# One level of Strassen's scheme in the feed-forward of a float32 decoder layer, with an out-projection computed by rows

**Profile.** One profiled execution on the slowest core, in us unless ns is written; L12 is line 12 of the kernel. 1 busy time (PEld: TensorE's weight loads), 2 busy tenths in 40 slices (PEclk: granted clock), 3 DMA queues, 4 the chain that ended last, 5 costly groups with the idle time before them and its releaser, 6 DMA issues.

```text
span 2247.2 us, 25284 instructions
## 1 busy us (share of the span) xinstructions
PE 2191.1 (98%) x10231; PEld 1795.4 (80%) x10231; DVE 969.8 (43%) x1622; ACT 712.6 (32%) x1082; POOL 146.8 (7%) x116
## 2 busy tenths in 40 slices
PE   8999999998799999999999999999999999999998
PEld 6888767777488888888888888888888888888887
DVE  6623676776823353323334332333423234242253
ACT  5222566666713262212122221212222121222223
POOL 3000011121200000000000000000000000000000
PEclk9999999999999999999999999999999999999999
DMA  8770311221152222332222232222332222233221
GB/s 320 224 211 24 89 45 55 62 60 27 66 197 94 94 94 94 99 107 94 93 93 93 98 106 95 93 93 93 95 107 96 93 93 93 96 106 97 94 94 75
DMA packets 126453, 227.72 MB, mean 101 GB/s; under 512 B 6384, under 2 KB 28976, under 8 KB 126256
## 3 DMA queue, kind: packets, MB, share of 16 engines
q1 hardware_dynamic: 124048, 222.58, 30.5%
q10 hardware_dynamic: 2336, 4.20, 0.5%
HBM read 207.89 MB, written 18.87 MB: 101 GB/s over the span
## 4 chain that ended last, share of the span: by engine, by line
PE 94%; ACT 2%; DVE 2%; issue 1%; DMA 0%; ACTq 0%; DVEq 0%
PE bank L1553 26%; PE bank L1554 26%; PE bank L1555 26%; PE bank L1719 3%; PE bank L1823 2%; PE bank L1827 2%; PE bank L1825 2%; PE bank L1793 2%; PE bank L1920 2%; PE bank L1751 2%; PE bank L1604 1%; ACT raw L904 0%; ACT w_lo L827 0%; PE bank L1699 0%; PE bank L1701 0%
## 5 line engine op out<-in xcount | busy, mean ns | idle before, releaser
L1047 DVE TENSOR_TENSOR w_lo<-raw,w_hi 128x2048 fp32r<-128x2048 f32 x160 | 366.7, 2292 | 1070.5 <-ACT w_hi L759 1070.4
L1553 PE MATMUL bank<-act_lo,w_hi 128*128 128x512 f32 x1920 | 749.9, 391 | 3.3 <-DVE w_lo L1047 2.7
L1554 PE MATMUL bank<-act_hi,w_lo 128*128 128x512 f32 x1920 | 747.7, 389 | 0.0
L1555 PE MATMUL bank<-act_hi,w_hi 128*128 128x512 f32 x1920 | 747.6, 389 | 0.0
L759 ACT ACTIVATE w_hi<-raw 128x2048 fp32r<-128x2048 f32 x160 | 306.6, 1917 | 1166.9 <-PE bank L1555 1160.5
L1553 PEld LDWEIGHTS bank<-act_lo,w_hi 128*128 128x128 f32 x1920 | 360.7, 188 | 79.3 <-issue 4.5
L1555 PEld LDWEIGHTS bank<-act_hi,w_hi 128*128 128x128 f32 x1920 | 360.8, 188 | 75.4
L1554 PEld LDWEIGHTS bank<-act_hi,w_lo 128*128 128x128 f32 x1920 | 360.8, 188 | 74.9 <-issue 0.5
L1555 PE MATMUL bank<-ff_hi,w_hi 128*128 128x512 f32 x656 | 255.2, 389 | 0.0
L1553 PE MATMUL bank<-ff_lo,w_hi 128*128 128x512 f32 x656 | 255.2, 389 | 0.0
L1554 PE MATMUL bank<-ff_hi,w_lo 128*128 128x512 f32 x656 | 255.2, 389 | 0.0
(11 more groups left out here) (195 smaller groups left out, 1634.4 us busy)
## 6 DMA issues: line engine op xcount, KB each, us to landing
raw<-in_w_gate SPq DMA_DIRECT2D x44, 1024.0 KB, 5.1
raw<-in_w_up SPq DMA_DIRECT2D x44, 1024.0 KB, 5.1
raw<-in_w_down SPq DMA_DIRECT2D x44, 1024.0 KB, 5.0
raw<-in_w_in SPq DMA_DIRECT2D x16, 1024.0 KB, 11.4
raw<-in_w_out SPq DMA_DIRECT2D x16, 1024.0 KB, 5.1
mini_raw<-in_w_in SPq DMA_DIRECT2D x56, 256.0 KB, 2.8
bias_scratch<-prob_x SPq DMA_DIRECT2D x32, 320.0 KB, 7.7
proj_kv<-in_x SPq DMA_DIRECT2D x4, 1024.0 KB, 8.9
```

What stands on the lines that cost most here:

```text
L1047: nc.vector.tensor_tensor(w_lo[:, step % RING, 0:n], raw[:, step % RAW, 0:n], w_hi[:, step % RING, 0:n].bitcast(F32), ALU.subtract)\
L1553: nc.tensor.matmul(dst[c][:, :], wh[:, t, cs], x_lo(t), start=start, stop=False)
L1554: nc.tensor.matmul(dst[c][:, :], wl[:, t, cs], x_hi(t), start=False, stop=False)
L1555: done = nc.tensor.matmul(dst[c][:, :], wh[:, t, cs], x_hi(t), start=False, stop=stop)
```

**Old kernel.**

- time, median of 3 runs: 2254.71 us (2253.17 to 2256.07)
- span of the profiled execution: 2247.2 us (its own time is not listed)
- TensorE (PE) busy: 2191.1 us, 98%
- weight loads (PEld): 1795.4 us, 80%
- VectorE (DVE) / ScalarE (ACT) / GpSimd (POOL) busy: 969.8 / 712.6 / 146.8 us
- chain of work that ended last: PE 94%, ACT 2%, DVE 2%, issue 1%
- DMA: 227.72 MB, mean 101 GB/s

**Task.**

```python
x = x + jnp.concatenate([o_a, o_b], axis=-1) @ w_out[layer]
h = rms_norm(x, norm_ffn[layer])
x = x + (jax.nn.silu(h @ w_gate[layer]) * (h @ w_up[layer])) @ w_down[layer]
return rms_norm(x, norm_final)
```

**Patch.** The feed-forward is computed by the Winograd form of Strassen's scheme, one level. Two 256-row halves of the tokens and two halves of the features make four blocks of the activations (B11 to B22), and two halves of the rows and columns of a 2048x512 stretch of `w_gate` or `w_up` make four quadrants (A11 to A22); seven products of sums replace eight. `P0` numbers pieces of 128x1024 of split weights, 14 a group, in a ring of four. Group 0 (the gate of the first block) is computed plainly, in 384 matmuls of 256 tokens; groups 1 to 21 (the other gate and up stretches) have 336 matmuls each with 256 moving columns. Groups 22 to 31 are the down-projection of the first ten blocks, two blocks and half the output columns at a time: 168 matmuls each with a tile of hidden tokens stationary and 512 columns of `w_down` moving. The down-projection of the last block keeps its plain form (192 matmuls), without the transposes of the residual. VectorE makes four sums of whole quadrants per group, in place, and combines the products as they leave the banks. The hidden values of a block are kept until all gates and ups are done: GpSimd makes their sums, and the seven split operands go to a scratch tensor in DRAM and back. The out-projection has the tokens stationary, so that its result lies by rows; it is added to `x`, squared by ScalarE, scaled by the row factor, and turned by 64 transposes (`turn`) before the feed-forward starts. The transposed copy of `x` is no longer stored to DRAM and read back. All loops over blocks are unrolled.

```diff
--- before.py
+++ after.py
+HALF_TOK = SEQ // 2
+HALF_K = D_MODEL // 2
+HALF_COLS = UNIT_COLS // 2
+HALF_KT = KT // 2
+PIECE = 1024
+W_RING = 4
+DOWN0 = 2 * FF_BLOCKS
+CHUNKS = (FF_BLOCKS - 1) // 2
+GROUPS = DOWN0 + 2 * CHUNKS
+LAST_UP = DOWN0 - 1
+LAST_DOWN = GROUPS - 1
+LAST_BLOCK = FF_BLOCKS - 1
+SLOTS = 6
+
+
+P0 = [0] + [8 + 14 * n for n in range(GROUPS)]
+
+
+
+PRODUCTS = ["P1", "P5", "P2", "P6", "P7", "P3", "P4"]
+H_PLACE = {"A11": 0, "S1": 1, "A12": 2, "S2": 3, "S3": 4, "S4": 5, "A22": 6}
+H_SPLITS = ["A11", "A22", "S1", "S3", "S2", "A12", "S4"]
+X_OPERAND = {"P1": "B11", "P5": "T1", "P2": "B21", "P6": "T2", "P7": "T3", "P3": "B22", "P4": "T4"}
+X_PLACE = {"T2": 0, "T3": 1, "T4": 2, "B22": 3, "T1": 4, "B21": 5, "B11": 6}
+X_MADE = {"B11": 0, "B21": 2, "B12": 4, "B22": 6, "T1": 8, "T2": 10, "T3": 12, "T4": 14}
+
+
...
+        def piece_hi(p):
+            at = (2048, 3072, 0, 1024)[p % W_RING]
+            return w_all[:, at:at + PIECE]
+
...
+        def piece_raw(n, k):
+
+            if n == 0:
+                role = ("A11", "A21", "A12", "A22")[k // 2]
+            elif n < DOWN0:
+                role = ("A11", "A21", "A12", "A11", "A21", "A11", "A22")[k // 2]
+            else:
+                role = ("B11", "B12", "B21", "B12", "B11", "B22", "B12")[k // 2]
+            return quad(n, role)[:, PIECE * (k % 2):PIECE * (k % 2 + 1)]
+
+
...
+            def load_quad(n, role):
+
+
+                slot = QUAD_SLOT[n][role]
+                if n < DOWN0:
+                    w, c0 = (w_up if n % 2 else w_gate), UNIT_COLS * (n // 2)
+                    k0 = HALF_K if role[2] == "2" else 0
+                    c0 += HALF_COLS if role[1] == "2" else 0
+                    sp.dma_start(slot_flat(slot).rearrange("p (t c) -> p t c", t=HALF_KT),
+                                 rows(w, k0, HALF_KT, c0, HALF_COLS)).then_inc(quad_in[slot], 16)
+                    return
+                chunk, q = divmod(n - DOWN0, 2)
+                k0 = 2 * UNIT_COLS * chunk + (HALF_COLS if role[1] == "2" else 0)
+                c0 = 2 * UNIT_COLS * q + (UNIT_COLS if role[2] == "2" else 0)
+                dst = slot_flat(slot).rearrange("p (b t c) -> p b t c", b=2, t=2)
+                for b in range(2):
+                    sp.dma_start(dst[:, b, :, :], rows(w_down, k0 + UNIT_COLS * b, 2, c0, UNIT_COLS))\
+                      .then_inc(quad_in[slot], 16)
+
...
-            scale_gate(0)
-            with pool.Fori(0, LOOPS) as i:
-                scale_gate(4, i)
-            scale_gate(4 * (FF_BLOCKS - 1))
+            def up_times_gate(block, made, f, t):
+
+                n = 2 * block + 1
+                pool.wait_ge(made, n)
+                pool.wait_ge(gate_silu, 4 * block + 4)
+                nc.gpsimd.tensor_tensor(quarter(f, t), up_stage, quarter(f, t), ALU.mult)\
+                  .then_inc(h_made, 1)
+
+            def h_add(block, k, dst, a, b, op):
+                if block or k:
+                    pool.wait_ge(h_sum, 4 * block + k)
+                nc.gpsimd.tensor_tensor(quarter(*dst), quarter(*a), quarter(*b), op)\
+                  .then_inc(h_sum, 1)
+
+            for block in range(FF_BLOCKS):
+                up_times_gate(block, c22_made, 1, 1)
+                up_times_gate(block, c12_made, 0, 1)
+                if block < LAST_BLOCK:
+                    pool.wait_ge(h_made, 3 * block + 2)
+                    pool.wait_ge(h11_made, block + 1)
+                    pool.wait_ge(h_lo_done, 7 * block + 2)
+                    h_add(block, 0, (1, 1), (0, 1), (1, 1), ALU.add)
+                    h_add(block, 1, (0, 1), (0, 0), (0, 1), ALU.subtract)
+                    h_add(block, 2, (0, 0), (1, 1), (0, 0), ALU.subtract)
+                up_times_gate(block, c21_made, 1, 0)
+                if block < LAST_BLOCK:
+                    pool.wait_ge(h_made, 3 * block + 3)
+                    pool.wait_ge(h_lo_done, 7 * block + 6)
+                    h_add(block, 3, (1, 0), (1, 0), (0, 0), ALU.subtract)
+
...
+            def piece_hi_of(n, k):
+
+                p = P0[n] + k
+                if p < W_RING:
+                    if p < 2:
+                        act.wait_ge(unit_done, OUT0 + N_OUT - 1)
+                    else:
+                        act.wait_ge(tile_done, TT)
+                else:
+                    act.wait_ge(piece_done, p - W_RING + 1)
+                down = n >= DOWN0
+                if n == 0 and k % 2 == 0:
+                    role = ("A11", "A21", "A12", "A22")[k // 2]
+                    act.wait_ge(quad_in[QUAD_SLOT[n][role]], arrived(n, role))
+                elif n and k in (0, 4):
+                    role = (("A11", "A12"), ("B11", "B21"))[down][k // 4]
+                    act.wait_ge(quad_in[QUAD_SLOT[n][role]], arrived(n, role))
+                elif n and k == 2:
+                    act.wait_ge(w_sum1, n)
+                elif n and k == 6:
+                    act.wait_ge(w_sum2, n)
+                elif n and k == 8:
+                    act.wait_ge(w_sum3, n)
+                elif n and k == (12 if down else 10):
+                    act.wait_ge(w_sum4, n)
+                nc.scalar.activation(piece_hi(p), piece_raw(n, k), ACT.Copy).then_inc(piece_hi_done, 1)
+
...
+            def h_hi_of(block, j):
+
+
+                if block == LAST_BLOCK:
+                    f, t, made = ((0, 0, 0), (1, 1, 1), (0, 1, 2), (1, 0, 3))[j]
+                    act.wait_ge(h_saved[0], 16 * 7 * LAST_BLOCK // 2)
+                    act.wait_ge(h_saved[1], 16 * 7 * LAST_BLOCK // 2)
+                    src, dst = quarter(f, t), h_last[:, f, t, :, :].rearrange("p a c -> p (a c)")
+                else:
+                    n = 7 * block + j
+                    f, t = ((0, 0), (1, 1), (1, 1), (0, 1), (0, 0), (1, 0), (1, 0))[j]
+                    made = (0, 1, None, None, None, 3, None)[j]
                     if n >= 2:
-                        act.wait_ge(act_lo_done, KT + n - 1)
-                    nc.scalar.activation(ff_stage[:, n % 2, :], yT[:, k, :], ACT.Copy,
-                                         scale=g_ffn[:, k:k + 1]).then_inc(xg_staged, 1)
-                    act.wait_ge(xg_staged, n + 1)
-                    nc.scalar.activation(dst[0][:, k, :], ff_stage[:, n % 2, :], ACT.Copy)\
-                      .then_inc(act_hi_done, 1)
-
-
-            for step in range(OUT0 + 2, OUT0 + N_OUT + 2):
-                split_hi(step)
-                if step == OUT0 + 6:
-                    residual_tiles(0)
-                if step == OUT0 + N_OUT + 1:
-                    act.wait_ge(unit_done, FF0)
-                    residual_tiles(4)
-                if step >= OUT0 + 5 and (step - 2 - OUT0) % 4 == 3:
-                    q = (step - 2 - OUT0) // 4
-                    for c in range(4 * q, 4 * q + 4):
-                        act.wait_ge(bank_read, ALL_READ + c + 1)
-                        if c >= 2:
-                            act.wait_ge(square_added, KT + c - 1)
-                        nc.scalar.activation(square[c % 2], yT[:, c, :], ACT.Square)\
-                          .then_inc(squared, 1)
-
-            def silu(base, i=0):
-                for t in range(4):
-                    act.wait_ge(bank_read, base + t + 1 + i * READ_PER_BLOCK)
-                    nc.scalar.activation(ff_gate[:, t, :], ff_gate[:, t, :], ACT.Silu)\
-                      .then_inc(gate_silu, 1)
-
-            def ff_hi_of(base, i=0, dst=ff_hi):
-                for t in range(4):
-                    act.wait_ge(ff_staged, base + t + 1 + i * 4)
-                    nc.scalar.activation(dst[:, t, :], ff_stage[:, t % 3, :], ACT.Copy)\
-                      .then_inc(ff_hi_done, 1)
-
-            for c in (2, 3, 4):
-                residual_tiles(4 * c)
-                split_hi(FF0 + c)
-            root(2)
-            split_hi(FF0 + 5)
-            silu(OUT_READ)
-            split_hi(FF0 + 6)
-            split_hi(FF0 + 7)
-            with act.Fori(0, LOOPS) as i:
-                for j in range(PER_BLOCK):
-                    split_hi(LOOP0 + j, i, PER_BLOCK)
-                    if j == 1:
-                        ff_hi_of(0, i)
-                    if j == 5:
-                        silu(OUT_READ + 4, i)
-            for j in range(12):
-                split_hi(TAIL0 + j)
-                if j == 1:
-                    ff_hi_of(4 * LOOPS)
-                if j == 5:
-                    silu(READ_TAIL)
-                if j == 9:
-                    ff_hi_of(4 * LOOPS + 4, dst=act_hi)
-            for q in range(4):
-                step = LAST0 + q
-                act.wait_ge(raw_in[step % RAW], 16 * (step // RAW + 1))
-                act.wait_ge(unit_done, TAIL0 + 11 if q == 3 else TAIL0 + 8)
-                nc.scalar.activation(last_weights(q, act_hi, w_hi), raw[:, step % RAW, :], ACT.Copy)\
-                  .then_inc(hi_done, 1)
+                        act.wait_ge(h_saved[n % 2], 16 * (n // 2))
+                    else:
```

(415 more changed lines are left out.)

836 lines of the change are left out of this document (609 added, 227 removed).

**Predicted.** The prediction took TensorE to bound the feed-forward: from 2255 us, fewer matmuls take off 120 us (66 in gate and up, 54 in down) and waits add 32, about 2167 us, with a range of 2115 to 2230 us.

**Outcome.** The kernel now needs 5.5% less time.

The changed kernel takes 2129.27 us (2127.7 to 2133.03, 4 runs) against 2255.16 us (4 runs): a ratio of 0.9447, 95% interval 0.9433 to 0.9460, or 126 us less. Each time is 1.7 us above the span of its execution; the profiled execution of before, with 2247.2 us, was shorter than any of the timed ones, so the two profiles are only 119 us apart.

The account below looks back on a forecast made before the run.

Parts of the forecast that it names:

- A weight load overlaps the one before, so a matmul of 256 columns takes 120 ns: Gate and up: 7440 matmuls of 256 columns at 120 ns take 893 us, against 959 before, 66 us off.
- The strongest way to slower: Gate and up: loads of ever new tiles don't overlap, 188 ns a matmul, adding 506 us, near 2670 us; slower had 0.09.
- 20 us of idle TensorE where the norm stands between the projections: Before the feed-forward: the norm's chain, then four blocks and four sums, leave TensorE idle, adding 20 us.
- 12 us of stalls: Gate, up and down groups: VectorE, in order with a three-piece lead, and two buffers for hidden-value stores add 12 us.
- 227 ns for 512 columns: Down-projection: 1872 matmuls of 512 columns at the step of before take 425 us against 479, 54 us off.
- the two waits: The added 20 us of idle TensorE at the norm and 12 us of stalls in the groups.

**Why the prediction was right on the main point, and where its sum was off.**

The prediction was 2167 us with a range of 2115 to 2230 us; the kernel took 2129.3. Direction and mechanism hold, and the main cause of the outcome is shown: **TensorE's matmuls set the time of the feed-forward, and one block product of eight was left out of it.** With one of the seven products computed twice, and nothing else changed, the kernel took 2300.6 us; so the product left out is worth 171 us, and everything else that the change does costs about 45 us of that. That execution is a single one; times of one kernel lay up to 6 us apart here.

- *A weight load overlaps the one before, so a matmul of 256 columns takes 120 ns.* The mechanism is right: in 500 us of gate and up groups there were 4287 weight loads, each recorded as 188 ns, and a step of 116.7 ns. The strongest way to slower, 188 ns a matmul and 2670 us in all, did not come. The size was off: at 116.7 ns in place of 120 the 7440 matmuls took about 25 us less than the sum had. The 120 ns had been read from a burst of eight matmuls of the attention scores, and the burst was not misread: in the changed kernel eight loads of the scores again take 1.02 us, and with weights and activations moved to the same place within 256 bytes the long stretch of gate and up stepped at 120.0 ns too. What the step depended on, and the sum did not have, is where the two operands lie in memory.

```profile
503.81 1.02 PEld L2401 LDWEIGHTS bank<-w_all 128*128 128x128 f32 x8 [1.70 <-DVE w_all L1709]
```

- *20 us of idle TensorE where the norm stands between the projections.* Beside the step, this was the term furthest off. From the first transpose to the end of the plainly computed first gate group took 54.5 us (804.8 to 859.3), where the sum had 74 us (46 for the matmuls, 8 for the transposes, 20 idle). Out of all of the feed-forward TensorE waited 2.9 us. The chain add, square, root, scale, turn, raise and split was long, but it ran by halves of the tokens: the first half's root was taken at 802.0 us, before the out-projection's last matmuls (804.0), the second half was scaled only from 817 us on, and it and the later blocks and sums were made while TensorE multiplied the first.
- *12 us of stalls, since VectorE works at 32 of 40 us and 35 of 38, in order.* VectorE's load was near the forecast, 425 of 500 us in gate and up (80% was forecast, 85% measured) and 260 of 300 in down (92% and 87%), but behind the first group only 0.5 us of wait came from it. That the lead of three pieces covered the places where it combines products fits this, and no run took the lead away. A share of 85 to 87% is no wait by itself.
- *227 ns for 512 columns* was carried over from before as if it belonged to the shape. After, it was 233.3 ns: 1680 down matmuls took 11 us more than the sum had, and the stages ahead of the feed-forward, whose matmuls the change leaves equal in number, ended 10.8 us later (1584 such matmuls x 6.6 ns are 10.5), which the sum left out. The reason is the new order of the tensors in memory: with the kernel before changed only by 32 unused bytes ahead of the weights it took 2294.5 us, 40 more, and its matmuls of activations with weights showed the same slower step. Putting weights and activations of the changed kernel at the same place within 256 bytes brought 512 columns back to 226.7 ns.

Together: -25, -18, -12, +11 and +11 are -33 us. Between the two profiled executions the sum missed by 31 us (119 for 88), between the medians by 38 (126 for 88). That the three terms of the place, -25, +11 and +11, nearly cancel is luck; with equal places, as the sum's two steps had them, the kernel took 2137.0 us, 30 less than the forecast, which is about what the two waits had too much.

So the scheme gives 171 us, and about 45 go back: eight products in this form would cost some 28 us more for their shorter matmuls (8448 x 116.7 ns for 4224 x 226.7), the slower 512-column step some 23 us in all, and the passage with its transposes 10; the transposes at the end of before, 6 to 8 us, are saved. That adds up to some 54 us, where the profiled executions of the two kernels with eight products differ by 52 (2298.9 and 2247.2) and the times by 46, since the profiled execution of before was 5 us shorter than its median. These parts are counted from the traces, not measured one by one. What also stays open is why the place of the operands counts; only three distances within 256 bytes were seen (0, 32 and 64).

**What to carry to other kernels.**

Where TensorE is full for the whole stage, price a change by its matmuls times the step of each shape, and take the step from matmuls whose operands lie against each other as they will after the change; here 3 ns of step were 25 us. Leaving out one product in eight paid although VectorE went from a third to 85% busy: every dependence on VectorE had a lead of several pieces, and TensorE waited 0.5 us for it behind the first group. And when a change moves tensors, compare the step of matmuls that it doesn't touch: in this kernel 32 bytes were worth 40 us.

**What the runs showed of the hardware that was not expected.**

The step from one float32r matmul to the next, each with its own 128x128 tile loaded, at granted clock 1.00 (2.4 GHz), from the start of one record to the next, by how far the two operands' places lie apart within 256 bytes (worked out from the order and sizes of the tensors):

| apart | 512 columns | 256 columns | seen in |
|---|---|---|---|
| 0 | 226.7 ns in both | 120.0 ns in the second | before; changed kernel rearranged |
| 32 | 233.3 ns in both | 116.7 ns in the first | changed kernel; before with 32 bytes more |
| 64 | 233.3 ns (down groups) | 117.8 ns | changed kernel with 32 bytes more |

At equal places 256 columns more cost 106.7 ns, so a matmul costs its columns at that rate and about 13 ns, whatever its width; 32 bytes apart, the step of 512 columns is twice that of 256, so it goes with the columns. So the same arrangement was good for one shape and bad for the other. At 32 bytes it did not depend on traffic: the step was 233.3 ns in the in-projection, the out-projection and the down groups, at very different loads of the other engines. At 64 bytes the distance alone doesn't settle it: in the in-projection of that kernel, where the activations move, the step was 229.0 ns for most of the stage and 233.3 between 60 and 90 us, and no run shows why. The Trainium skill, "TensorE: Matmul & The Clock Gate", section "Part 2: What happens when you issue a matmul", says that loading the next tile's weights "doesn't steal SBUF read bandwidth from the running matmul". The traces agree that loads run beside matmuls (188 ns each, at a step of 116.7); but 32 bytes between the places of the two operands made the kernel before 1.8% slower, so the one is not without effect on the other. By what path is open.

VectorE's sums of quadrants and GpSimd's sums of hidden values stretched where they ran at the same time. Of the kernel after, by line (busy us, mean ns):

```profile
L2015 DVE TENSOR_TENSOR raw<-raw 128x2048 f32<-128x2048 f32 x10 | 33.8, 3377 | 0.0
...
L2015 DVE TENSOR_TENSOR proj_q<-proj_q 128x2048 f32<-128x2048 f32 x6 | 13.7, 2285 | 0.0
```

```profile
L1036 POOL TENSOR_TENSOR proj_q<-proj_q 128x512 f32<-128x512 f32 x40 | 98.9, 2473 | 76.2 <-DVE late L2002 73.8
```

Of the kernel before:

```profile
L742 POOL TENSOR_TENSOR ff_gate<-ff_gate,work 128x512 f32<-128x512 f32 x44 | 55.5, 1292 | 1443.4 <-ACT ff_gate L977 1443.4
```

The same operation of VectorE takes 3377 ns beside GpSimd's sums, which lie over each of the ten in the trace, and 2285 where none does; GpSimd's takes 2473 ns, where one of that size took 1292 before. The Trainium skill, "SBUF — State Buffer", section "SBUF: two separate sides", has the two engines share a port pair that one holds for a whole instruction, VectorE with two inputs from SBUF among them when GpSimd's instruction reads SBUF; the lengths agree with that, but no run here took GpSimd's sums away, so it is argued and not shown. TensorE didn't wait for either sum.
